# Attention of a hybrid decoder: five early output units split into passes, one pass per step ahead of the transposes

**Profiler page.** How to read it: one execution, slowest core, us unless ns; L and a number is a source line. 1 busy time by engine, 2 the same in 40 slices (tenths; PEclk the granted TensorE clock), 3 DMA queues, 4 the chain that set the end, 5 groups by cost and what they waited for, 6 DMA issues and landing times.

```text
span 1310.8 us, 15989 instructions
## 1 busy us (share of the span) xinstructions
PE 1290.9 (98%) x6218; PEld 1054.8 (80%) x6218; DVE 849.4 (65%) x1142; ACT 493.5 (38%) x758; POOL 637.2 (49%) x302
## 2 busy tenths in 40 slices
PE   7999999999999999999999999999999999999999
PEld 4888886787888888888878888867878888888887
DVE  8789885846888117775237799677477761377720
ACT  6332556744223112223344245566432221122220
POOL 2986661144444444444468776512444444444442
PEclk9999999999999999999999999999999999999999
DMA  6232331123333323333232322301333233233332
GB/s 222 81 97 65 97 89 33 28 94 113 97 97 115 101 74 97 97 98 110 84 111 82 87 65 92 87 25 53 99 106 97 97 106 103 81 97 97 109 111 87
DMA packets 40939, 120.49 MB, mean 92 GB/s; under 512 B 6432, under 2 KB 10656, under 8 KB 40864
## 3 DMA queue, kind: packets, MB, share of 16 engines
q1 hardware_dynamic: 40864, 119.46, 29.3%
HBM read 114.20 MB, written 2.10 MB: 89 GB/s over the span
## 4 chain that ended last, share of the span: by engine, by line
PE 90%; DVE 5%; ACT 2%; POOL 2%; DMA 1%; issue 1%; SPq 0%; POOLq 0%; ACTq 0%
PE bank L504 26%; PE bank L517 26%; PE bank L509 25%; PE bank L718 3%; PE bank L506 1%; ACT G L1079 1%; PE bank L766 1%; DMA raw<-in_w_in 1%; POOL wl L362 1%; PE bank L663 1%; PE bank L755 1%; DVE G L1568 1%; PE bank L596 1%; PE bank L611 1%; DVE ssum L1196 1%; PE bank L745 1%
## 5 line engine op out<-in xcount | busy, mean ns | idle before, releaser
L362 POOL TENSOR_TENSOR wl<-raw,wh 128x1024 fp32r<-128x1024 f32 (+3 forms) x208 | 507.1, 2439 | 629.4 <-ACT wh L903 385.1
L903 ACT ACTIVATE wh<-raw 128x1024 fp32r<-128x1024 f32 (+3 forms) x208 | 218.6, 1052 | 267.3 <-PE bank L509 207.9
L504 PE MATMUL bank<-xl,wh 128*128 128x512 f32 x1088 | 282.4, 397 | 0.0
L517 PE MATMUL bank<-xh,wl 128*128 128x512 f32 x1088 | 271.1, 391 | 0.0
L509 PE MATMUL bank<-xh,wh 128*128 128x512 f32 x1056 | 261.0, 389 | 0.0
L504 PEld LDWEIGHTS bank<-xl,wh 128*128 128x128 f32 x1088 | 202.8, 188 | 48.2 <-issue 5.9
L517 PEld LDWEIGHTS bank<-xh,wl 128*128 128x128 f32 x1088 | 203.2, 188 | 41.7
L509 PEld LDWEIGHTS bank<-xh,wh 128*128 128x128 f32 x1056 | 198.3, 188 | 41.5
L1230 DVE TENSOR_TENSOR x<-x,bank 128x512 f32<-128x512 f32 x64 | 43.9, 685 | 228.5 <-PE bank L517 228.4
L504 PE MATMUL bank<-ml,wh 128*128 128x512 f32 x512 | 137.5, 395 | 0.0
L517 PE MATMUL bank<-mh,wl 128*128 128x512 f32 x512 | 127.5, 389 | 0.0
(11 more groups left out here) (304 smaller groups left out, 1357.8 us busy)
## 6 DMA issues: line engine op xcount, KB each, us to landing
raw<-in_w_gu SPq DMA_DIRECT2D x88, 512.0 KB, 3.5
raw<-in_w_in SPq DMA_DIRECT2D x52, 512.0 KB, 3.7
raw<-in_w_dn SPq DMA_DIRECT2D x32, 704.0 KB, 4.1
raw<-in_w_ol SPq DMA_DIRECT2D x16, 384.0 KB, 3.1
raw<-in_w_oe SPq DMA_DIRECT2D x16, 256.0 KB, 2.6
x<-in_x SPq DMA_DIRECT2D x8, 256.0 KB, 6.2
raw<-in_w_first SPq DMA_DIRECT2D x4, 512.0 KB, 3.8
out_x<-x SPq DMA_DIRECT2D x8, 256.0 KB, 4.6
```

The source lines that it names most:

```text
L362: tt(wl[:, p, 0:cols], raw[:, p, 0:cols], wh[:, p, 0:cols].bitcast(F32), ALU.subtract).then_inc(wl_full, 1)
L504: mm(bank[b][:, :], wh[:, p, k * P:(k + 1) * P], lo[:, k, :], start=(k == 0), stop=False)
L517: w = mm(bank[b][:, :], wl[:, p, k * P:(k + 1) * P], hi[:, k, :], start=False, stop=(k == K - 1))
L903: fn(wh[:, p, 0:cols], raw[:, p, 0:cols], ACT.Copy).then_inc(wh_full, 1)
```

**Timings so far.**

| what | us |
|---|---|
| median of 3 runs | 1314.4 |
| lowest and highest run | 1314.1, 1315.09 |
| profiled execution, its own time by the profile (first to last instruction) | span 1310.8 |
| TensorE (PE) busy | 1290.9 (98%) |
| VectorE (DVE) busy | 849.4 (65%) |
| GpSimd (POOL) busy | 637.2 (49%) |
| ScalarE (ACT) busy | 493.5 (38%) |

**Computes.**

```python
for l in range(DEPTH):                       # 2
    proj = rmsnorm(x, ln1_g[l]) @ w_in[l]
    # attention: 4 heads, blocks of 128 queries, causal
    s = q @ k.T * scale; p = softmax(where(causal, s, -inf))
    a = p[:, :, 0] - lam * p[:, :, 1];  o_a = rmsnorm(a @ v, sub_g) * (1 - lambda_init)
    # S5: its output passes a gate
    g = gelu(y);  o_c = g * sigmoid(g @ w_glu + b_glu)
    mixed = concatenate([o_a, o_b, o_c, o_d])
    x = x + mixed @ w_out[l]
    ...                                      # gated MLP, added to x
```

**Change tried.** The first five early units run as 15 passes, pass n - 1 in step n, ahead of `turn(n)`. ScalarE's weight copies (`prep`) and VectorE's additions (`residual`) move to steps 3, 6, 9, 12 and 15; the additions stand behind `combine(l, n + 1)` and `maxima(n + 2)` of their step. Units 0, 2 and 4 use bank 0, units 1 and 3 bank 1. The other three early units stay where they were.

```diff
-BESIDE = [1, 5, 7, 9, 13, STEPS - 1]
+SPREAD = 5
...
+            spread_unit = [0]
+
+            def early_pass(n):
+
+                b, part = (n // 3) % 2, n % 3
+                if part == 0:
+                    spread_unit[0] = next(number)
+                    pe.wait_ge(wh_full, spread_unit[0] + 1)
+                    claim(b, resid)
+                g = spread_unit[0]
+                p = g % 2
+                if part == 2:
+                    pe.wait_ge(wl_full, g + 1)
+                for k in range(KEARLY):
+                    w = mm(bank[b][:, :], (wh, wh, wl)[part][:, p, k * P:(k + 1) * P], (early_lo, early_hi, early_hi)[part][:, k, :],
+                           start=(part == k == 0), stop=(part == 2 and k == KEARLY - 1))
+                if part == 1:
+                    w.then_inc(wh_free, 1)
+                if part == 2:
+                    w.then_inc(unit_done, 1)
+
...
                 for n in range(STEPS):
                     if n + 2 < STEPS:
                         scores(n + 2)
-                    if n == BESIDE[-1]:
+                    if n == 1:
+                        pe.wait_ge(mixed_ready, nth(mixed_ready, KEARLY))
+                    if 1 <= n <= 3 * SPREAD:
+                        early_pass(n - 1)
+                    if n == STEPS - 1:
                         unit(1, KEARLY, early_hi, early_lo, resid)
                     turn(n)
                     if n == GATES:
                         s5_glu()
-                    if n == BESIDE[0]:
-                        pe.wait_ge(mixed_ready, nth(mixed_ready, KEARLY))
-                    if n in BESIDE[:-1]:
-                        unit(BESIDE.index(n) % 2, KEARLY, early_hi, early_lo, resid)
...
-                    if n - 1 in BESIDE:
+                    if n >= 3 and n % 3 == 0:
                         prep()
...
                 for n in range(STEPS):
-                    if n - 1 in BESIDE:
-                        residual(BESIDE.index(n - 1), BESIDE.index(n - 1) % 2)
                     if n + 1 < STEPS:
                         combine(l, n + 1)
                     if n + 2 < STEPS:
                         maxima(n + 2)
+                    if n >= 3 and n % 3 == 0:
+                        residual(n // 3 - 1, (n // 3 - 1) % 2)
                     if n == GATES:
```

**Forecast.** TensorE bounds the whole span, but the loop scores, maximum, exponential, combination paces attention's first steps. Product 2.9 us later, 0.5 us back: net about 2.4 us per layer, 4.8 us for two, giving 1319.2 us, between 1315.8 and 1322.5.

**Outcome.** Run time went up by 0.81%.

The changed kernel took 1325.43 us (median of 4 runs, 1324.14 to 1326.48), against 1314.4 us before: 11.0 us or 0.81% slower, ratio 1.0081, 95% interval 1.0069 to 1.0093. The forecast was 1319.2 us, with 1322.5 as the upper end. The way was right, the size was not.

What follows compares the result with a forecast made beforehand.

Steps and rivals of the forecast that it cites:

- the product starts at about 221.3: 2.9 us later: Step 3 of attention: the gate product waits for unit 0's addition behind combination 4 and both maxima, starting 2.9 us later.
- can only fill those waits: First steps of attention: the change adds no arithmetic and can only fill TensorE's waits, 3.1 us in all per layer.
- I take 0.5 us back: Steps 5 and 7: covering most of a 0.46 us wait and under 0.9 us around step 7 returns 0.5 us.
- the strongest way to the other side: With an early addition, product loses nothing, passes fill about 1.5 us per layer: 1311.4 us; faster by over 0.2%: 0.08.
- the one of 0.46 us at the scores in step 5: TensorE's 0.46 us wait at the scores of step 5, most of which pass 3 was to cover.
- pass 6 does wait for its logarithm: Around step 7: pass 6 must itself wait for the logarithm that empties bank 0; less than 0.9 us may come back.

**Why the forecast had the direction and missed the size.**

**The main cause of the 11.0 us is one VectorE addition.** The gate product of step 3 overwrites bank 0, in which the first early unit is summed, so it waits until VectorE has added that bank to x. The change ended this unit in step 3 instead of step 1 and put the addition behind a combination and two maxima: TensorE waited 2.48 us. With this addition alone put first in step 3 the changed kernel took 1319.67 us, 5.8 us less. With this addition alone put late in the kernel before, and no unit split, that kernel took 1324.93 us, 10.4 us more; in its profiled execution the gate product also took 5.6 us longer over the two layers, mostly at half clock, against 1.7 us of slow matmuls in the changed kernel, so 10.4 us is no share of the 11.0. The other 5.2 us stay when the addition comes first: they are the price of the splitting and of what moved with it.

**Step "the product starts at about 221.3: 2.9 us later": right.** The gate product, it said, starts that much later because of the addition. Measured from the first scores of the layer, it starts 2.87 us later (15.23 against 12.36), in both layers.

**Missing step: what TensorE's clock does after such a wait.** The forecast counted the wait and left the product at 3.6 us. In layer 0 of the changed kernel the granted clock fell to 0.50 within the product, and from its start to the next `attend` went 5.20 us instead of the 3.51 us of layer 1, where it did not fall: 1.7 us. Where the late addition stood alone in the old kernel it fell in both layers, and the product took 2.5 and 3.1 us longer; with the addition first, and a wait of 0.43 us, it fell in neither. The Trainium skill, "TensorE: Matmul & The Clock Gate", Part 1 (The HAM clock gate), reports that in three measured kernels the gate passed 4 or 8 of 8 pulses and never a number between. The rows agree, 0.50 and 1.00, with other values only in stretches in which it switches: the 0.81 of 222.90 to 223.60 is 1.00 up to 223.30 and 0.55 behind.

**Step that failed: the change "can only fill those waits", and "I take 0.5 us back".** The forecast set against the late product 0.5 us per layer of covered waits, and put the cost of splitting and of the moved weight copy at nothing. Layer 1, free of the clock, shows the term: the product starts 2.87 us late, but the first late unit, behind attention, starts 4.48 us late. So not 0.5 us came back, 1.6 us more went. This is what carried the time past the 1322.5 us at which the forecast ended: the clock's 1.7 us on top of the forecast would have given 1320.9 us, while 4.48 us in each of two layers give 1323.4 us without it. Where the 1.6 us went:

- 0.5 us to a weight copy of ScalarE. The forecast named it, with its 0.64 us, as standing ahead of the exponentials of step 5, but did not add it. Those exponentials start 3.48 us late in layer 1, where the next `attend` behind the product is 2.94 us late: the difference is the copy. With the addition first it is the same: 1.41 us and 0.88 us. From there the lateness stays as it is to the transposes of step 7 (1.41 us with the addition first, the pass that now stands ahead of them taken off), because the loop of VectorE and ScalarE ends the waits between. TensorE's own order does not set this: taking away the longest single wait there, 1.26 us for the copy of head 0, turned it into waits for the next results of the same loop, and step 7's transposes started within 0.01 us of where they had.
- 1.0 us behind step 7, where TensorE is full and each split is paid: about 0.07 us per pass for starting on its own, eight passes, and 0.4 us in which the last head's sum waits for its square. With only units 2 to 4 split, away from the product, the landmarks show just this 1.0 to 1.1 us in each layer; that kernel took 1317.18 us, 2.7 us more than before. Nothing came back at step 7, since the pass placed there must wait 0.54 us for a logarithm that empties its bank.
- 0.1 us to the product, which takes 3.51 us after a wait instead of 3.44.

**Sum.** Measured to the first late unit, layer 1 lost 4.5 us: 2.9 us to the late product, 0.1, 0.5 and 1.0 us to the rest. Layer 0 has 1.7 us of slow matmuls besides. That is 4.5 + 6.2 = 10.7 us. With the addition first each layer lost 2.46 us: the product still starts 0.81 us late, because one pass and the addition now stand ahead of it, and the other terms are the same. So the place of the addition alone is worth 2.0 us per layer and the clock's 1.7 us, 5.8 us in all, as much as the medians show. The profiled executions differ by 11.6 us; the 0.9 us left lies ahead of the first scores of layer 0, where the kernels do the same and executions scatter.

**Step "the passes would fill about 1.5 us of the waits in each layer", if the addition came early enough (the strongest way to the other side): they fill almost nothing.** With the addition first the kernel was 5.2 us slower than before, not 3 us faster. The forecast had single waits right: the one of 0.46 us at the scores in step 5 is gone, and pass 6 does wait for its logarithm (0.29 us). But a wait covered in one place came back in another: the scores computed in step 3 wait 1.00 us instead of 0.36 as the wait of 0.55 us at the transposes of step 3 goes, and the wait of 1.25 us for the copy of head 0, which a whole unit had covered, is new. Still the place ahead of the transposes is worth having: with the passes behind them the kernel (addition first) took 1322.49 us and lost another 1.3 us in layer 1 by the trace, because the last pass, the addition and the product then stand one behind the other.

Left open: why the clock fell in layer 0 and not in layer 1 after equal waits. The part of the weight copy is read from the traces; no kernel was run with the copy moved alone.

**What to carry to other kernels.**

Before splitting a unit over steps, list who next needs its bank and where the engine that empties it stands in its own order: a drain placed behind other work holds the next user for all of that work. Filling waits with work from elsewhere in the same stretch shortens nothing as long as another engine's loop ends the waits; removing one wait of that loop shows only the next. Small work moved along with a change, here a weight copy of 0.6 us on ScalarE, costs nearly its whole length when it lands ahead of that loop (0.54 us here). And price a long wait on TensorE higher than its length: of the four waits of 2.5 to 2.7 us in these traces, three came with matmuls at half clock.

**What the hardware showed that was not expected.**

- A gap of 2.5 us on TensorE was followed by a clock of 0.50 in one layer and 1.00 in the other of the same execution; in the old kernel with the late addition it fell to 0.50 in both layers, already within the gap of 2.70 us (0.65 on average in it in layer 0, where it was at 1.00 for the first 0.8 us of the gap). A float32 matmul of 128x512 then took 1061 ns instead of 592.
- With the passes behind the transposes no wait of TensorE was over 1.31 us, and yet four matmuls in step 6 of layer 0 took 2.04 us instead of 1.17, at a granted clock of 0.51. In the 20 us before them TensorE had waited six times, for 0.2 to 1.3 us.
- Four matmuls of 128x512 on their own take 1.00 to 1.01 us from start to the next instruction, where twelve in one stretch take 2.83 us (0.94 for each four).
- From the first late unit of a layer to the next attention or the end, the seven profiled executions agree within 0.1 us over 583 and 397 us; the start of layer 0's attention, ahead of which all kernels do the same, scatters by 2.5 us.
